# Hardware loops for three head pairs, and a new order of loads between two stages, in a hybrid attention layer

## What was changed

Four things change.

1. The turns 1 to 3 of the A stage become a hardware loop on ScalarE, VectorE and TensorE, with `it` a register, so semaphore values that depend on `it` are computed.
2. The copy of the bias from `bias_d` to `bias_q_d` (eight heads, 128 rows of 256) is one DMA issued by SyncE in group 0 of the projection, in place of two issued by GpSimd at the setup.
3. SyncE issues the two strips of `w_ple` straight after the first two `p` tiles. `load_x(1, 1)` follows them. Tile 2 is loaded by `next_tile(2, 0)`, after the LayerNorm vectors.
4. GpSimd combines tile 0 after B store 27 rather than 28 and no longer waits for the last `bshift_ready`; it combines tile 1 without waiting for the eighth split of the output weights.

```diff
@@ -625,6 +625,10 @@
                         load_v_weights(g, 2 * a - 4 + i // 4)
                     if a == 3 and i == 0:
                         load_trig(g)
+                    if a == 4 and i == 0 and g == 0:
+                        sp.dma_start(bias_q_d.rearrange("(h q) c -> h q c", q=P),
+                                     bass.AP(tensor=bias_d.tensor, offset=127, ap=[[384, A_HEADS], [-1, P], [1, 256]])
+                                     ).then_inc(bias_stored, 16)
                     if (a, i) in ((0, 5), (1, 1)) and g > 0:
                         store_key(g - 1, a)
                     for b, o in outs_at(a, i):
@@ -635,7 +639,7 @@
                     if m == 0 and g + 1 == GROUPS:
                         sp.wait_ge(v_split, KT * GROUPS)
                         sp.wait_ge(w_split, 72 * GROUPS)
-                        sp.wait_ge(bias_stored, 32)
+                        sp.wait_ge(bias_stored, 16)
                         load_bias(0, 0, first_loaded[0])
                         for i in range(OUT_SLOTS):
                             u = unit(g, "q", BK - 1, 4 - OUT_SLOTS + i)
@@ -832,15 +836,10 @@
             load_strip(KT + 7)
             for t in range(2):
                 load_p(t, t)
-            sp.wait_ge(cw_split, KT - 1)
-            load_x(1, 1)
-            sp.wait_ge(y_joined, 1)
-            sp.wait_ge(y_ready, 1)
-            sp.wait_ge(y_split, 1)
-            load_tile(2, 0)
             for n in range(2 * KT, 2 * KT + 2):
                 sp.wait_ge(cw_split, n - 4)
                 load_strip(n)
+            load_x(1, 1)
 
             def store_out(t, slot, done=None):
                 sp.wait_ge(done or shifted, 1 if done else t + 1)
@@ -869,8 +868,7 @@
                     load_x(t + 2, slot)
                 store_out(t, i % 3)
 
-            sp.wait_ge(p_split, 1)
-            load_p(2, 0)
+            next_tile(2, 0)
             store_recip_b(1)
             sp.wait_ge(brecip_stored, 16 * 8)
             stage_c(0, 0, None)
@@ -910,11 +908,6 @@
                     pool.dma_start(trig_d[c, :, TB * g:TB * g + TB], swap[16 * g:16 * g + 16, c, :]
                                    ).then_inc(setup_stored, 16)
             pool.dma_start(bias_d[:, 0:384], bias_row[:, :]).then_inc(setup_stored, 16)
-            pool.wait_ge(setup_stored, 16 * 17)
-            for half in range(2):
-                pool.dma_start(bias_q_d.rearrange("(h q) c -> h q c", q=P)[:, half * 64:half * 64 + 64, :],
-                               bass.AP(tensor=bias_d.tensor, offset=127 - 64 * half, ap=[[384, A_HEADS], [-1, 64], [1, 256]])
-                               ).then_inc(bias_stored, 16)
 
             def store_yb(d):
                 pair, s, i = b_unit(2 * d)
@@ -947,10 +940,8 @@
 
             for d in range(B_DOUBLES):
                 store_yb(d)
-                if d == B_DOUBLES - 4:
-                    pool.wait_ge(bshift_ready, B_ALL)
+                if d == B_DOUBLES - 5:
                     y_tile(0, 0, True)
-            pool.wait_ge(cw_split, KT)
             y_tile(1, 1, True)
             pool.wait_ge(ln_loaded, 32)
             with pool.Fori(0, 5) as it:
@@ -1118,7 +1109,7 @@
 
             for i in range(A_TURN):
                 a_step(0, i)
-            for it in range(1, A_HEADS // 2):
+            with act.Fori(1, A_HEADS // 2) as it:
                 for i in range(A_TURN):
                     a_step(it, i)
             for i in range(A_TURN, A_TURN + A_DRAIN):
@@ -1551,7 +1542,7 @@
 
             for i in range(A_TURN):
                 a_step(0, i)
-            for it in range(1, A_HEADS // 2):
+            with dve.Fori(1, A_HEADS // 2) as it:
                 for i in range(A_TURN):
                     a_step(it, i)
             for i in range(A_TURN, A_TURN + A_DRAIN):
@@ -1852,7 +1843,7 @@
                 if i == 5:
                     pe.wait_ge(unit_done, 58 * GROUPS)
                 a_step(0, i)
-            for it in range(1, A_HEADS // 2):
+            with pe.Fori(1, A_HEADS // 2) as it:
                 for i in range(-1, A_TURN - 1):
                     a_step(it, i)
             for i in range(A_TURN - 1, A_TURN + A_DRAIN):
```

## What the kernel has to compute

```python
D_MODEL, SEQ, CHUNK, HEAD_DIM, A_HEADS, B_HEADS, B_KV_HEADS = 1024, 4096, 64, 64, 8, 8, 2
...
def reference(x, p, positions, w_in, rel_bias, sinks, w_out, ln_g, ln_b, w_ple_proj, w_ple_gate):
...
        proj = x @ w_in[i]
        aq, ak, av, ag, bq, bk, bv, bg = jnp.split(proj, split_at, axis=-1)
        ya = chunk_relbias_attention(...)   # 8 heads, own chunk + 8 previous chunks, relative bias
        ya = ya * jax.nn.silu(ag)
...
        yb = sliding_window_sink_gqa(...)   # 8 heads, 2 KV heads, window of 2 chunks, sinks
        yb = yb * jax.nn.silu(bg)
        mix = jnp.concatenate([ya, yb], axis=-1) @ w_out[i]
        h = DN_ALPHA * x + mix
        h = h + jax.nn.sigmoid(h @ w_ple_gate[i]) * (p[i] @ w_ple_proj[i])
        x = layer_norm(h, ln_g[i], ln_b[i])
```

## Baseline

| | |
|---|---|
| median of 3 runs | 2622.55 us (2621.86 to 2623.4) |
| profiled execution | 2621.86 us, span 2620.0 us |
| TensorE (PE) busy | 2491.2 us, 95% |
| VectorE (DVE) busy | 1709.8 us, 65% |
| ScalarE (ACT) busy | 1181.3 us, 45% |
| GpSimd (POOL) busy | 379.3 us, 14% |
| DMA | 402.51 MB, mean 154 GB/s |

### One profiled run, no edit

The page is one execution under the profiler, slowest core; times in us unless marked ns, Lnnn a source line. Parts: engine busy times, 40 slices in busy tenths (PEclk is TensorE's granted clock), DMA queues, the critical chain, the costliest instruction groups (busy, mean ns, idle before and its releaser), DMA issues. The chain is left out here.

```text
span 2620.0 us, 37832 instructions
## 1 busy us (share of the span) xinstructions
PE 2491.2 (95%) x13620; PEld 2166.0 (83%) x13620; DVE 1709.8 (65%) x3215; ACT 1181.3 (45%) x2406; POOL 379.3 (14%) x226
## 2 busy tenths in 40 slices
PE   6999999999999999999999998978999999999997
PEld 5778887888789778989999998866888888888886
DVE  8887788768786878378888886874333343433333
ACT  4343443343333434288888886862223222222322
POOL 0100000000000000000000000113443434344441
PEclk9999999999999999999999998978999999999999
DMA  3645365535544554656666547955545544354540
GB/s 133 199 146 153 109 205 161 146 120 187 162 120 159 184 158 105 197 196 200 207 205 191 167 136 250 303 153 162 125 118 125 117 115 119 111 122 109 125 114 32
DMA packets 352693, 402.51 MB, mean 154 GB/s; under 512 B 83857, under 2 KB 257057, under 8 KB 346785
## 3 DMA queue, kind: packets, MB, share of 16 engines
q1 hardware_dynamic: 348544, 390.34, 50.8%
q0 software_dynamic: 4000, 10.25, 1.3%
HBM read 265.50 MB, written 136.07 MB: 153 GB/s over the span
## 5 line engine op out<-in xcount | busy, mean ns | idle before, releaser
L1628 DVE TENSOR_TENSOR y_lo<-y_raw,y_hi 128x1024 fp32r<-128x1024 f32 x32 | 39.2, 1225 | 395.1 <-ACT y_hi L1136 395.1
L978 ACT ACTIVATE wop_hi<-w_raw 128x512 fp32r<-128x512 f32 x288 | 174.1, 622 | 185.5 <-DVE w_raw L1269 153.1
L923 POOL DMA_DIRECT2D yb_d<-y_b x32 | 20.4, 637 | 1632.7 <-DVE y_b L1601 1632.7
L1528 DVE CUSTOM_DVE_ANT_0 prob<-psum,bias 128x640 f32<-128x640 f32 (+4 forms) x256 | 199.3, 778 | 73.5 <-issue 72.9
L1107 ACT ACTIVATE prob<-prob,small 128x640 f32<-128x640 f32 (+4 forms) x256 | 203.9, 797 | 60.6 <-DVE small L1528 60.6
L1730 PE MATMUL psum<-xs_lo_b,wop_hi 128*128 128x512 f32 x528 | 208.0, 394 | 0.0
L1730 PE MATMUL psum<-xt_hi,wop_hi 128*128 128x512 f32 x480 | 190.6, 397 | 16.7 <-issue 7.2
L1730 PE MATMUL psum<-wo_hi,y_hi 128*128 128x512 f32 x512 | 203.6, 398 | 0.2 <-DVE wo_lo L1623 0.2
L1544 DVE TENSOR_TENSOR pt_lo<-psum,pt_hi 128x640 fp32r<-128x640 f32 (+4 forms) x256 | 199.2, 778 | 4.1 <-ACT pt_hi L1116 4.1
L1730 PE MATMUL psum<-wo_lo,y_hi 128*128 128x512 f32 x512 | 200.6, 392 | 0.0
L1730 PE MATMUL psum<-wo_hi,y_lo 128*128 128x512 f32 x512 | 200.4, 391 | 0.0
(11 more groups left out here) (209 smaller groups left out, 6469.6 us busy)
## 6 DMA issues: line engine op xcount, KB each, us to landing
w_raw<-in_w_blocks SPq DMA_DIRECT2D x168, 256.0 KB, 4.0
qk_d<-stage_out SPq DMA_DIRECT2D x72, 512.0 KB, 4.3
v_d<-stage_out SPq DMA_DIRECT2D x64, 320.0 KB, 2.3
bq_d<-stage_out SPq DMA_DIRECT2D x64, 256.0 KB, 4.0
g_d<-stage_out SPq DMA_DIRECT2D x64, 256.0 KB, 2.4
ya_d<-y_a SPq DMA_DIRECT2D x128, 128.0 KB, 2.5
bq<-bq_d SPq DMA_DIRECT2D x32, 512.0 KB, 5.8
y_two<-ya_d SPq DMA_DIRECT2D x32, 512.0 KB, 4.7
```

What stands on the lines that cost most here:

```text
L923: pool.dma_start(yb_d[pair * P:pair * P + 4 * HEAD, t0:t0 + 4 * CHUNK].rearrange("(h d) t -> d h t", d=HEAD), y_b[:, d % 2, :, :]).then_in ...
L978: act.activation(wop_hi[:, n % W_RING, :, :], w_raw[:, i, :, :], ACT.Copy).then_inc(w_hi_done, 1)
L1528: dve.tensor_tensor_reduce(out=prob[:, r, NBW - n * P:NBW].rearrange("p (a b) -> p a b", a=2), in0=psum[:, 0:2, 0:n * P // 2], in1=bias[:, ...
L1628: dve.tensor_tensor(y_lo[:, :, :], y_raw[:, s, :, :], y_hi[:, :, :].bitcast(f32), ALU.subtract).then_inc(y_split, 1)
```

## A guess before measuring

The prediction took TensorE to bound the A stage and to starve at the passage to the output stage; its terms, -3 - 2 - 7 + 2 + 1 = -9 us, gave 2613 us, range 2604 to 2631.

## Measured

The edit cost 0.53% of the run time.

| | before | after |
|---|---|---|
| median | 2622.20 us (2621.62 to 2623.40, 4 runs) | 2637.41 us (2633.91 to 2641.02, 4 runs) |
| ratio to before | | 1.0053, 95% interval 1.0040 to 1.0066 |
| profiled execution, span | 2620.0 us | 2636.6 us |
| TensorE busy | 2491.2 us | 2492.2 us |

The change makes the kernel 15.2 us slower. TensorE's busy time grew by 1.0 us and the span by 16.6 us, so nearly all of the loss is time in which it stands. It stands 6.4 us at the two turns of the A loop, where it stood not at all, and 20.4 us in place of 11.9 us between the last B copy and the transposes of output tile 1.

What follows compares the result with a forecast made beforehand.

Steps and rivals of the forecast that it cites:

- The price of the loops: A attention stage: turning three of its four head pairs into hardware loops was priced at 0 to +3 us.
- the inference from one loop to the other: Output stage to A stage: TensorE's output loops cross their turns with waits of 0.4 us at most; waits there are sparse.
- The rival that was named: A stage: computed waits lengthen 192 looped TensorE tiles by 0.1 us each, +19 us, about 2632 us; slower given 0.26.
- Tile 0 earlier: Passage to output stage: GpSimd combines tile 0 one store earlier, worth up to 4.0 us, taken as 3.
- Tile 1 earlier: Passage to output stage: tile 1's 2.30 us wait for the last output-weight split goes, gaining 2 us.
- The `w_ple` strips: Passage to output stage: strips issued ahead of tile 2 end TensorE's 6.98 us wait, gaining 7 us.
- what comes back: Output stage: tile 2 loads later and VectorE splits it before adding tile 1's residual, costing 2 us.
- The moved bias copy: Projection, group 0: the bias copy moved there should be about 0.

## Looking back

### Why the prediction was wrong

**The price of the loops.** The prediction gave the three hardware loops of the A stage 0 to 3 us, from the output stage, which already runs in such a loop and shows no wait at its turns. They cost 13 us, and this is the main cause of the outcome. With the three loops alone the kernel took 2637.93 us against 2619.32 us, as slow as with the whole change; with TensorE's loop alone it took 2635.52 us. The loss lies at the two turns of TensorE's loop, where it jumps back to its start, 6.9 and 5.7 us: at the first TensorE stands 3.12 us between its last scores and the next values, with no engine to wait for, and is granted 0.50 of its clock in the 6 us behind; at the second it stands 3.23 us.

**Why the turns cost here and not in the output stage.** The step that failed is the inference from one loop to the other. They differ in two ways, and both are needed. First, the length of the body: TensorE's instruction queue fetches 5 packets of 16 KB in the output stage's first pass (six tiles, 696 matmuls) and none in the 600 us after it, while the A loop (916 matmuls a pass) fetches 9 packets in each of its first two passes. Second, what is issued ahead of the turn: 48 matmuls, 11 us of work, in the output stage, and four score matmuls, 0.8 us, in the A stage. Edits of the output loop show it, with one run each for the two with 12 tiles. With its body doubled to 12 tiles, the queue fetched 12 packets in each of the two passes and the time stayed (2621.82 us against 2621.60). With the turn moved behind eight short transposes and the body left at six tiles, it stayed as well (2621.28 against 2623.29). With both, TensorE stood 7.11 us at the turn, and one tile took 35.1 us in place of 25.5. The pause is the fetch of the loop's first instructions, as far as the traces can tell: a packet starts within each of these pauses, and the next pass begins 2.6 to 2.9 us after it starts, also at the turn that costs nothing, where TensorE is still busy for those 2.9 us. No row names the fetch as what ended the pause, and no run made a turn of the A loop itself free.

The Trainium skill, "Runtime: NRT & Kernel Launch", section "Instruction fetch mechanics", says that a taken branch whose target isn't in the current two-page window forces a fetch before execution goes on, that instructions come in blocks of 16 KiB, and that TensorE holds 128 KiB. The traces agree with the size: a body that took 5 packets is kept and one that takes 9 is not, with 128 KiB, 8 blocks, between them. With the window of two pages they don't agree, and here the measurement decides, as the body that took 5 packets ran four more passes without a fetch.

**The rival that was named.** The strongest way to the other side was that computed waits lengthen each of the 192 looped tiles by 0.1 us, hence 2632 us. The direction was right, the mechanism was not, and that 2632 us lies near the measured 2637 us is luck: between the turns the distance to the kernel before stays within 0.1 us over 60 tiles. Computed waits cost nothing that these traces show.

**Tile 0 earlier.** The prediction gave 3 us for combining tile 0 one store earlier. GpSimd now combines it behind the store of the 28th copy of the B result and no longer behind that of the 29th. From the 28th copy to the 32nd, the last, all three kernels with the new order took 21.4 us and all seven with the old one 25.4 us: 4.0 us. The mechanism was right and the size somewhat low.

**Tile 1 earlier.** The prediction gave 2 us for dropping GpSimd's wait for the eighth split of the output weights. GpSimd did start earlier, and ran beside VectorE's last two splits of the output weights, which then took 8.05 us together in place of 2.29 us; TensorE stood 5.8 and 1.65 us for them. From the last B copy to the transposes of output tile 0 the changed kernel took 20.6 us against 14.8 us. So in the changed kernel this term had the wrong sign: the dropped wait had kept the two engines apart. The Trainium skill, "SBUF — State Buffer", section "Who interferes with whom", says that a VectorE instruction with two inputs in SBUF contends with a GpSimd instruction that reads SBUF. The trace agrees: the two splits, which read two tiles, took 8.05 us. A small instruction was held as well: a `tensor_scalar` of 128x4 that reads a tile and one value for each partition went from 0.23 us to 3.19 us while GpSimd combined tile 0. With this wait alone dropped from the kernel before, the hold-up was the same 8.05 us, and the time didn't change (2620.42 against 2619.32 us, ratio 0.9998, interval 0.9982 to 1.0014), since the later wait for `w_ple` took up the delay.

**The `w_ple` strips, and what comes back.** The prediction took 7 us for the `w_ple` strips issued ahead of tile 2's loads, and let 2 us come back for tile 2. The wait of 6.98 us did go, and the 116 matmuls around it took 25.8 us at granted clock 1.00 in place of 30.8 us at 0.80 and 0.86. But TensorE then waited 11.6 us for the residual of tile 1, where it had waited 1.0 us, and the tile behind it took 27.9 us in place of 25.5, at a clock of 0.91. The term for what comes back was mis-sized: 13 us, not 2. In all, from the transposes of output tile 0 to those of tile 2 the changed kernel took 65.3 us against 64.3 us, where the prediction had a gain of 5 us. The prediction overlooked that a second wait stood right behind the first: in the kernel before, GpSimd began tile 2 only at 1807.28, 42 us after the last B copy, when the LayerNorm vectors had landed, and TensorE already waited 1.0 us for what follows from it. Loading tile 2 ahead of the LayerNorm vectors, in the new order without the loops, didn't bring it back, the wait was 12.1 us; GpSimd needs both before it combines tile 2. From the last B copy to the transposes of tile 1, six kernels with the old order took 51.0 to 53.8 us and three with the new one 58.0 to 59.0 us; to those of tile 2, 76.5 to 79.3 us and 85.7 to 86.8 us. So the new order loses 6 to 8 us there, more than the earlier tile 0 gains, and without the loops the change is worth nothing that was measured: 2623.84 us against 2619.32 us, ratio 1.0014, interval 0.9997 to 1.0030.

**The moved bias copy.** The copy of the bias that SyncE now issues was put at 0. The A stage began 1.3 us later than before in the changed kernel and 1.8 us earlier in the one with the same copy and no loops, so a difference of that size is not the copy's. No run isolated it.

**What stays open.** Why the packet starts 0.2 to 0.3 us after TensorE's last matmul in the A stage and 4.3 us after it in the output stage with 12 tiles, which is what makes the pause 7.1 us there and not 3; and the exact length at which a body ceases to be kept, which lies between 696 and 916 matmuls, or 5 and 9 packets, in these traces.

### What to carry to other kernels

Before a written-out sequence becomes a hardware loop, count the instruction packets that one pass fetches, and look at what is issued ahead of the turn: a loop that was fetched anew in each pass stood 3 to 7 us at a turn with about 1 us of work issued ahead of it, and not at all with 11 us ahead, and the busy TensorE of this kernel then also ran 3 to 6 us at its lower clock. An existing loop of another length is no evidence. A wait that seems to idle an engine may be what keeps GpSimd and VectorE apart, and where one stage passes into the next, dropping one wait only counts if the next input is there: add up to the last one that lands.

### What the runs showed of the hardware

- An instruction queue in the DMA view tells whether a loop's body is kept. TensorE's had 5 packets of 16 KB in the first pass of the six-tile loop and none in 600 us after it; with 12 tiles it had 12 in each pass.
- At a turn to instructions that weren't kept, the first matmul of the next pass came 2.6 to 2.9 us after the start of the fetched packet, in eight turns of five kernels.
- Semaphore waits against values computed in a loop cost nothing on TensorE at 1.81 us a tile and some four waits in each: over 60 tiles the distance to the written-out loop stayed within 0.1 us.
- A VectorE instruction of 128x4 elements took 3.19 us in place of 0.23 us beside GpSimd's products of two SBUF tiles, and two splits that take 2.29 us together took 8.05 us.
